# Moving a small GELU behind a dense block on ScalarE, with the hand-over of the picks, in a decoder block with expert retrieval

**Trace summary.** The page is one execution under the profiler, slowest core; times in us unless marked ns, Lnnn a source line. Parts: engine busy times, 40 slices in busy tenths (PEclk is TensorE's granted clock), DMA queues, the critical chain, the costliest instruction groups (busy, mean ns, idle before and its releaser), DMA issues.

```text
span 2573.1 us, 34646 instructions
## 1 busy us (share of the span) xinstructions
PE 2133.5 (83%) x11839; PEld 1588.0 (62%) x11839; DVE 1688.7 (66%) x2780; ACT 974.0 (38%) x1860; POOL 881.7 (34%) x632
## 2 busy tenths in 40 slices
PE   7999999999999999999993377777778876675756
PEld 6899888888888888878991144444445542221211
DVE  5888647767766766775687876667776854444452
ACT  4565545545545545545433022123236621110110
POOL 1400011001001000040035755545766765564574
PEclk9999999999999999999996688888887678887978
DMA  5444556665665665646689999999999999999998
GB/s 180 130 155 139 164 178 187 193 188 168 198 188 168 195 190 165 195 154 238 212 306 380 350 412 390 402 377 374 400 375 389 377 411 407 407 405 393 389 402 340
DMA packets 218940, 725.07 MB, mean 282 GB/s; under 512 B 32520, under 2 KB 67712, under 8 KB 157568
## 3 DMA queue, kind: packets, MB, share of 16 engines
q0 software_dynamic: 75584, 445.34, 43.8%
q1 hardware_dynamic: 142752, 278.14, 33.2%
q10 hardware_dynamic: 496, 0.23, 0.0%
HBM read 823.52 MB, written 4.26 MB: 322 GB/s over the span
## 4 chain that ended last, share of the span: by engine, by line
PE 50%; DMA 24%; POOL 9%; issue 9%; DVE 7%; ACT 1%; POOLq 0%; DVEq 0%; ACTq 0%
DMA u_slots<-in_peer_u_dram,eid 12%; DMA v_slots<-in_peer_v_dram,v_eid 11%; POOL v_slots L842 5%; PE accA L1973 5%; PE accA L1975 4%; PE accA L1974 4%; PE accB L1973 4%; PE accB L1975 4%; PE accB L1974 4%; POOL u_slots L818 4%; PE accB L1967 2%; PE accB L1966 2%; PE accB L1965 2%; DVE dot_junk L1751 2%; PE small L1983 2%
## 5 line engine op out<-in xcount | busy, mean ns | idle before, releaser
L1751 DVE CUSTOM_DVE_ANT_0 dot_junk<-u_slots,h 128x2048 bf16<-128x2048 f32 x240 | 550.0, 2292 | 368.9 <-DMA u_slots<-in_peer_u_dram,eid 346.7
L1312 DVE TENSOR_TENSOR w_lo<-w_raw,w_hi 128x1024 fp32r<-128x1024 f32 (+1 forms) x409 | 507.0, 1249 | 281.5 <-ACT w_hi L895 280.2
L895 ACT ACTIVATE w_hi<-w_raw 128x1024 fp32r<-128x1024 f32 (+1 forms) x420 | 442.1, 1057 | 401.0 <-PE accB L1975 121.5
L818 POOL DMA_INDIRECT u_slots<-in_peer_u_dram,eid x256 | 328.0, 1281 | 454.9 <-DVE dots L1751 326.0
L842 POOL DMA_INDIRECT v_slots<-in_peer_v_dram,v_eid x252 | 421.0, 1671 | 101.3 <-issue 89.5
L2434 PE MATMUL accA<-v_slots,weight 128*32 128x512 f32 x512 | 108.6, 993 | 205.7 <-DMA v_slots<-in_peer_v_dram,v_eid 189.3
L2434 PE MATMUL small<-v_slots,weight 128*32 128x512 f32 x496 | 100.5, 881 | 181.5 <-DMA v_slots<-in_peer_v_dram,v_eid 181.5
L1219 ACT ACTIVATE gelu_s<-dots 32x4 f32<-32x4 f32 x256 | 52.9, 207 | 456.4 <-DVE dots L1751 453.5
L2347 PE MATMUL pair_d<-h_t,u_t 128*128 128x256 f32 x768 | 181.7, 385 | 8.5 <-ACT u_t L1240 6.8
L2434 PEld LDWEIGHTS accA<-v_slots,weight 128*32 128x32 f32 x512 | 21.0, 151 | 254.8 <-issue 254.7
L1240 ACT ACTIVATE u_t<-small 128x512 f32<-128x512 f32 x96 | 54.9, 596 | 307.5 <-PE small L1983 249.6
(11 more groups left out here) (444 smaller groups left out, 4772.8 us busy)
## 6 DMA issues: line engine op xcount, KB each, us to landing
w_raw<-in_w_in_dram SPq DMA_DIRECT2D x168, 512.0 KB
w_raw<-in_w_in_dram SPq DMA_DIRECT2D x128, 256.0 KB
w_raw<-in_w_o_ssm_dram SPq DMA_DIRECT2D x64, 512.0 KB
dense_raw<-in_peer_u_dram SPq DMA_DIRECT2D x24, 1024.0 KB
dense_raw<-in_peer_v_dram SPq DMA_DIRECT2D x24, 1024.0 KB
w_raw<-in_w_o_attn_dram SPq DMA_DIRECT2D x32, 512.0 KB
w_raw<-in_w_out_dram SPq DMA_DIRECT2D x32, 512.0 KB
w_raw<-in_w_peer_q_dram SPq DMA_DIRECT2D x32, 512.0 KB
```

Of the source, the lines that this page charges most:

```text
L818: pool.indirect_dma_start(u_slots[:, n % U_RING, :], None, peer_u[0], bass.IndirectOffsetOnAxis(ap=eid[:, u, k:k + 1], axis=0), bounds_che ...
L895: act.activation(w_hi[:, slot, :, 0:w], w_raw[:, slot, :, 0:w], ACT.Copy).then_inc(hi_split, 1)
L1312: dve.tensor_tensor(w_lo[:, slot, :, 0:w], w_raw[:, slot, :, 0:w], w_hi[:, slot, :, 0:w].bitcast(F32), ALU.subtract).then_inc(lo_split, 1)
L1751: dve.tensor_tensor_reduce(dot_junk[:, :] if i >= PK else slot, slot, h2[:, u // PH, :], 1.0, 0.0, ALU.mult, ALU.add, dots[:, u % 2, k:k + ...
```

**Timings so far.**

| | us |
|---|---|
| median of 3 runs (lowest to highest) | 2571.87 (2571.51 to 2574.68) |
| the profiled execution: its own time | 2574.68 |
| its span in the profile | 2573.1 |

**Reference program.**

```python
q = (h @ w_peer_q).reshape(b, s, PEER_HEADS, 2, PEER_KEY_DIM)
sc = jnp.einsum('bshcd,hckd->bshck', q, peer_keys)
s1, i1 = lax.top_k(sc[..., 0, :], PEER_TOPK)
s2, i2 = lax.top_k(sc[..., 1, :], PEER_TOPK)
...
top_s, pos = lax.top_k(cand_s, PEER_TOPK)
eid = jnp.take_along_axis(cand_i, pos, axis=-1)
gate = jax.nn.softmax(top_s, axis=-1)
...
u = peer_u[eb]
act = jax.nn.gelu(jnp.einsum('bthkd,btd->bthk', u, hb), approximate=False)
vv = peer_v[eb]
return jnp.einsum('bthk,bthkd->btd', gb * act, vv)
```

**Patch.** Four things are changed together.

1. On ACT `unit_gelu(u + 1)` moves from ahead of the dense block of period 4u + 3 to behind all work of that period. For u = 0 there is no dense block in period 3, so nothing moves there; from u = 1 to 6 it changes places with a dense block (GELU of units 2 to 7), from u = 7 and 8 with the one-hot tiles of periods 31 and 35, and for later u with nothing. `copy_picks` moves behind it as well, to the end of period 27.
2. On PE the pick transposes stand behind dense block 23, and PE no longer waits there for the copies; `dense_gates(0)` still does.
3. On DVE chunk gates start one dot earlier (GATE_DOT 131 instead of 132), so that `gates_of(0)` stands ahead of `weights_of(7)`; `last_hot_of` goes along. `weigh_dense` stays.
4. `hot_gate` lies in the memory of `u_t` instead of that of `h2`, so `gates_of(0)` waits until PE has used all turns of `u_t`; a wait in `last_hot_of` for the same blocks' transposes goes.

```diff
@@ memory @@
-    top[0] = r_keys
+    top[0] = r_keys_t
     hot_gate = sb("hot_gate", [P, 2, CHUNK, DENSE])
@@ constants @@
-        MERGE_DOT, GATE_DOT, WEIGH_DOT, LAST_MERGE_DOT = 149, 132, 135, 244
+        MERGE_DOT, GATE_DOT, WEIGH_DOT, LAST_MERGE_DOT = 149, 131, 135, 244
@@ ACT @@
             for u in range(UNITS):
                 for q in range(4):
-                    if q == 3 and u + 1 < UNITS:
-                        unit_gelu(u + 1)
-                    if 4 * u + q == PICKS_AT:
-                        copy_picks()
                     dense_blocks(4 * u + q)
                     hots(4 * u + q)
                     if q == 1:
                         selected(u + 1)
+                if u + 1 < UNITS:
+                    unit_gelu(u + 1)
+                if 4 * u + 3 == PICKS_AT:
+                    copy_picks()
@@ DVE, gates_of @@
                 if k == 0:
+                    dve.wait_ge(ut_used, U_TURNS * DENSE)
                     dve.wait_ge(picks_back, 2)
@@ DVE, last_hot_of @@
-                if j < HOT_RING:
-                    dve.wait_ge(ut_full, U_TURNS * DENSE)
@@ PE, turn_picks @@
-                pe.wait_ge(ut_copied, U_TURNS * min(PICKS_AT - U_AT, DENSE))
+                pe.wait_ge(ut_copied, U_TURNS * DENSE)
@@ PE, beside @@
-                if period == PICKS_AT:
-                    turn_picks()
-                    pe.wait_ge(picks_back, 2)
                 if dense_u(period) is not None:
                     dense_dots(dense_u(period))
+                if period == PICKS_AT:
+                    turn_picks()
```

More of the change, by code:

```diff
@@ L2406, in beside @@
                     pe.wait_ge(h2_copied, KC // 2)
+                if dense_u(period) is not None:
+                    dense_dots(dense_u(period))
                 if period == PICKS_AT:
                     turn_picks()
-                    pe.wait_ge(picks_back, 2)
-                if dense_u(period) is not None:
-                    dense_dots(dense_u(period))
                 for c in range(CHUNKS_EACH * (period - CHUNKS_AT), CHUNKS_EACH * (period - CHUNKS_AT + 1)):
```

**Forecast.** Bytes fetched by the DMA engines bound the dense-block stage; 62.8 + 8.9 + 4.4 = 76 us gave 2651 from the profiled 2574.7, 2648 against the median. Own range 2630 to 2664; stated range 2603 to 2674.

**Effect.** Change in run time: +2.5%.

The changed kernel takes 2638.9 us (median of four executions, 2630.9 to 2642.9) against 2572.0 for the kernel before in the same comparison: a ratio of 1.0253, 95% interval 1.0222 to 1.0284. That is 67 us more by the medians and 65 by the ratio; the forecast was 76 more. The two profiled executions lie 64 us apart (2574.7 and 2638.9 in all). A fifth execution of the changed kernel took 5611.9 us and is left out (counted in, it would make the median 2640.9).

A forecast was written before the change was run, and what follows sets the result against it.

The forecast's parts named there:

- The bound: Dense-block stage, 1460 to 1940 us: DMA engines busy 0.98, so bound by bytes fetched; lateness costs when they run dry.
- The waits and pauses: Units 2 to 5: DVE waits 18.1 us for the moved GELU, so POOL issues no gather for 23.3 us.
- The cover: Part of POOL's gap without idle DMA: 5.0 us from queued gathers plus 2.6 from SP's 1024 KB block load.
- the term of 62.8 us: Units 2 to 5: gap 23.3 less cover 5.0 and 2.6 costs 15.7 us each, four times.
- Unit 6: DVE reaches the weights later and POOL issues until 1854.33: gap 16.5 less 5.0 and 2.6 costs 8.9 us.
- Unit 7: DVE waits at `gates_of(0)` for the pick copies: gap 9.4 less 5.0 costs 4.4 us, no further block to load.
- Nothing gives that time back: Idle DMA time of the dense-block stage stays lost, since the DMA share is 1.00 afterwards.
- The other parts: PE's gains, the new `ut_used` wait, chunk gates one dot earlier, the dropped wait: taken at nothing, chunk gates bounded -2 to +5.
- B: Rival: queue keeps DMA busy 18.0 us, so 5.8 us a unit, nothing in units 6 and 7; 2595; 0.14 with half-way cases.
- C: Rival: no cover at all and knock-on, each DVE wait costs in full, 100 us; 2672; chance 0.09.
- D: Rival: faster, PE no longer held by busy ACT in periods 23 and 27, some 6 us; 2566; chance 0.03.
- E: Rival: as D, but PE's gain is hidden by the DMA; 2572, within 0.2%; chance 0.04.

The follow-up runs named there:

- a single drain: Kernel before with the GELU of unit 2 alone moved behind its block, one long gap instead of six: 2582.6 against 2572.5 us, ratio 1.0039.

**Why the prediction was near, and where its steps missed.**

The forecast named the right mechanism; its parts missed by up to some 5 us each, partly against one another, and the total by 9 (12 by the profiled executions). That it came so near is in part luck.

**The bound.** Right: by the medians the time follows the idle time of the DMA engines within some 3 us in all eight kernels. That PE's late weights are not it is shown by the run with late weights alone, where PE waits for weights seven times instead of once, up to 29.9 us, at +3 us in all.

**The waits and pauses.** Predicted 18.1 us of DVE for units 2 to 5; measured 18.2, 18.3, 17.7 and 18.7. Predicted 14.4 at unit 7 at `gates_of(0)`; measured 14.9, released by the pick copies. Predicted pauses of 23.3 us; measured 23.5, 23.5, 23.2 and 22.7.

```profile
1996.69 0.56 DVE L1819 TENSOR_TENSOR hot_gate<-pick_t,iota_k 128x384 f32<-128x384 f32 x1 [14.88 <-ACT pick_t L1253]
...
2001.81 2.43 POOL L818 DMA_INDIRECT u_slots<-in_peer_u_dram,eid  x1 [12.66 <-DVE dots L1752]
```

**The cover.** Taken as 5.0 + 2.6 = 7.6 us, read from one pause whose share was 0.42 and from the size of the block load. Measured 8.7 on average over units 2 to 5, so 14.5 us of idle DMA each and not 15.7: the term of 62.8 us was 58.0. The packets of SP's queue tell the two terms apart. In each of the pauses of units 2 to 6 they are 1.05 MB and took 2.5 to 2.7 us of the 16 engines' time, as the forecast had it. So the mis-sized part is that of the gathers: 5.6, 7.8, 6.3 and 4.9 us in units 2 to 5, 6.1 on average, where the forecast took 5.0 from one pause. That pause held none of SP's data and has 5.0 by the packets too (9.06 with 4.0 idle). The other three of the kernel before are covered for 5.6 to 6.3 us, of which 2.2 to 2.7 are SP's. So the gathers' part is no constant; it ran from 3.1 to 7.8 us, by what is queued when the pause begins.

**Unit 6, the step that failed.** Predicted: DVE 13.6 us, pause 16.5, cost 8.9. Measured:

```profile
1895.56 0.99 POOL L842 DMA_INDIRECT v_slots<-in_peer_v_dram,v_eid  x1 [0.30 <-issue]
...
1910.54 0.18 DVE L1771 TENSOR_TENSOR share_s<-gelu_s,gm_s 128x16 f32<-128x16 f32 x1 [17.43 <-ACT gelu_s L1219]
...
1918.29 2.43 POOL L818 DMA_INDIRECT u_slots<-in_peer_u_dram,eid  x1 [21.74 <-DVE dots L1752]
```

The pause was 22.7 us and cost 13.3. The forecast carried over from the earlier trace rows that POOL is behind there and still issues late in the period. In the run with only the GELU moved that held: DVE waits 13.5 us, and 9.0 us are idle, as predicted. In the full change and with the GELU in mid block it didn't. In the full change POOL's last issue came 2.4 us behind DVE's arrival at the weights (1893.1) and not 4.8, and DVE waited 3.8 us longer. A state of queues that was read in one kernel need not stand four gaps later; what tips it is open.

**Unit 7, near by luck.** Predicted: a pause of 9.4 us, 5.0 of it covered, cost 4.4. Measured: a pause of 13.7, 10.7 of it covered, cost 2.9. Two misses cancel. POOL's last issue came 6.3 us behind DVE's arrival and not 10.2, the same carry-over from the earlier trace rows as in unit 6. And "there is no further block to load" was wrong: right behind POOL's last issue SP loads two tiles of 1024 KB.

```profile
1988.43 1.07 SPq L699 DMA_DIRECT2D x_back<-x_dram  x2
```

Their packets took 5.0 us of the 16 engines' time in this pause, which leaves 5.7 to the gathers. The forecast had put this term at nothing.

**What was not foreseen: idle time that comes back.** "Nothing gives that time back" was wrong. The four pauses of 7 to 9 us cost 5.1 us less idle DMA than before (3.1 instead of 8.2). So the sum by the trace is 58.0 + 13.3 + 2.9 - 5.1 = 69.1 us, where the forecast had 62.8 + 8.9 + 4.4 = 76.1. The rate per busy time changed little: by the packets 403 GB/s against 398 in the first stage, 391 against 400 in the second, over both 401 against 398, which is worth some 4 us.

**Where it shows.** The forecast put all 76 us into the first stage and nothing behind it. The first stage has 517 x 0.14 - 463 x 0.02 = 63 us more of idle DMA and is 54 longer; the second is 11 longer with 89 x 0.06 = 5 idle. The balance is the rate while busy, and bytes: the first stage moved 517 x 346 = 178.9 MB instead of 463 x 389 = 180.1, and the second 32.7 instead of 31.1. Work that was late in one stage is done in the next.

**The other parts.** Taken at nothing, -2 to +5; measured +3 (0.5 to 5.4).

**The rivals.** B (18 us of cover) fell: cover was 7.4 to 10.3 in ten pauses, though the landing of 18 us is real. The landing of one gather tells how long the slowest of its packets waited, not how long all engines have work: in unit 3 the share was 1.01 up to 9 us behind the last issue and 0.28 from 13 to 18. The fit of the Trainium skill ("DMA: Bandwidth & Descriptors", "Anatomy of one DMA"), which led to B, gives an estimate of 4.4 us for 1 MB; no run here timed a gather alone, and the traces do not bear out what I drew from it, that the rest of a landing is work of all 16 engines. C (no cover) fell with the same table. D and E fell in the first row of waits.

The other rule weighed, of the Trainium skill ("SBUF — State Buffer", the box on DVE blocking DMA), was taken to take off nothing. The trace agrees: the issues ahead of the pause take 0.99 us, the one under a dot 2.43, and the pauses of units 2 to 5 came within 0.6 us of those counted without it.

**What to carry to other kernels.**

Where buffers come free behind an engine that works in order, a wait of that engine costs the pause it causes in the queue of transfers less the work that the queues hold, here about 9 us in units 2 to 6, and a longer pause then costs one for one. That work has to be read for each place: over all pauses with idle DMA that were looked at it was 5 to 12.5 us, most where another queue had a load to do. So before moving a step later on one engine, look at what stands behind its consumer in line: moving the consumer behind four more dots took off 52 of 67 us although PE's waits for weights grew. And a wait in a list is not yet a cost: 87 us more of PE's waits for weights replaced 78 us of waits for v buffers and came with 3 us, while six waits of DVE of 13 to 21 us cost 64.

**What the runs showed of the hardware.**

- A gather that lands 18 us after its issue does not mean that the DMA engines have 18 us of work: in the changed kernel's pauses of units 2 to 6 they were full for 9 to 10 us behind the last issue, and the share reached nothing 15 to 19 us behind it.
- The same pause of POOL can cost more or less by what went before: at ids a pause of 7.2 to 7.4 us cost 1.4 to 1.8 us of idle DMA in the kernel before and 0.1 or less in the changed one. Behind a single drain the effect is gone some 200 us later.
- At a DMA share near 1.00 the rate per busy time was not constant: 391 to 403 GB/s by stage.
